# Four pairs of merge gate slabs in the last head round, with the branch splits under the last two slabs

## The edit

Four pairs of gate slabs (`AHEAD = 4`) move ahead of the merge instead of two. The last head's steps are spread over six of the eight slabs (`SPREAD = 6`). Under the other two the branch splits are placed, one `br` token for every second slab part: ScalarE makes the two high parts of a tile there, VectorE the two low parts. The merge loop runs over the four tiles that are left. The eight gate results need eight places, some of them new, and the eviction takes its place from the list. `slab_order()` and the phases follow `AHEAD`. The second block's splits stay where they were.

```diff
--- before.py
+++ after.py
@@ -39,7 +39,7 @@
 DVE_STEPS, LATE_STEPS = 26, 10
 LEAD = 2
 
-AHEAD = 2
+AHEAD, SPREAD = 4, 6
 AHEAD2 = 4
 RET_HEADS = 4
 FF2_TILES = 22
@@ -327,12 +327,13 @@
         sb_, pr, pt = head("logits", [P, T]), head("probs", [P, T]), head("probs_t", [P, T])
         nmax, lsum, rsum = [head(n, [P, NT]) for n in ("neg_max", "row_sum", "inv_sum")]
         osum, osc, ors = [head(n, [P, NT]) for n in ("osum", "osc", "ors")]
-        assert head.at <= 183 * KiB
+        assert head.at <= 176 * KiB
 
         head.at = 183 * KiB
         rawq = [head(f"raw_qkv{n}", [P, 3 + T]) for n in range(3)]
         raw_fq, raw_fk, raw_fv = [head(f"raw_{n}", [P, T]) for n in ("fq", "fk", "fv")]
-        gates_ahead = [rawq[0][:, 3:3 + T], rawq[1][:, 3:3 + T], rawq[2][:, 3:3 + T], raw_fq[:], raw_fk[:], raw_fv[:]]
+        gate_home = [at(f"gate_home{n}", [P, T], (176 + 2 * n) * KiB) for n in range(3)]
+        gates_ahead = [g[:] for g in gate_home] + [q[:, 3:3 + T] for q in rawq] + [a_out[:], raw_fq[:]]
 
         pre = Bump(80 * KiB, 112 * KiB)
         x_tok = pre("x_tok", [P, NT, D])
@@ -374,13 +375,21 @@
         LAST, places, part = [], [n for n, t in enumerate(ORDER) if is_slab(t)], 0
         for n, t in enumerate(ORDER):
             if n in places:
-                if (places.index(n) + 1) * 2 * AHEAD * KT // len(places) > part:
+                if (places.index(n) + 1) * SPREAD * KT // len(places) > part:
                     LAST.append(f"s{part // KT}.{part % KT}")
                     if part % KT == 0 and part:
                         LAST.append(f"e{part // KT - 1}")
                     part += 1
             elif t not in LATE and not is_evac(t):
                 LAST.append(t)
+        LAST.append(f"e{SPREAD - 1}")
+        for g in range((2 * AHEAD - SPREAD) * KT):
+            j, t = SPREAD + g // KT, g % KT
+            LAST.append(f"s{j}.{t}")
+            if t == 0 and j > SPREAD:
+                LAST.append(f"e{j - 1}")
+            if g % 2 == 0:
+                LAST.append(f"br{g // 2}")
         LAST.append(f"e{2 * AHEAD - 1}")
         FIRST = [t for t in ORDER if is_slab(t) or is_evac(t) or t in LATE]
         FIRST.remove("tq")
@@ -409,7 +418,7 @@
                 elif tok in stages:
                     stages[tok]()
 
-        HEAD_BANK = [0, 1, 0, 1, 0, 1, 0]
+        HEAD_BANK = [0, 1, 0, 1, 0, 1, 0, 1]
 
         def slab_bank(i, j):
 
@@ -532,19 +541,26 @@
 
         merge_g = mtmp
 
-        def branches_hi(act, rnd):
-
-            act.wait_ge(sem("branches_done"), rnd + 1)
-            for k in range(KT):
-                for hi, br in ((a_hi, br_a), (b_hi, br_b)):
-                    act.copy(hi[:, k, :], br[:, k, :]).then_inc(sem("br_hi"), 1)
-
-        def branches_lo(dve, rnd):
-            for k in range(KT):
-                for n, (hi, lo, br) in enumerate(((a_hi, a_lo, br_a), (b_hi, b_lo, br_b))):
-                    dve.wait_ge(sem("br_hi"), (rnd * KT + k) * 2 + n + 1)
-                    dve.tensor_tensor(lo[:, k, :], br[:, k, :], hi[:, k, :].bitcast(F32), ALU.subtract)\
-                        .then_inc(sem("br_lo"), 1)
+        def branch_hi(act, rnd, k):
+
+            if k == 0:
+                act.wait_ge(sem("branches_done"), rnd + 1)
+            for hi, br in ((a_hi, br_a), (b_hi, br_b)):
+                act.copy(hi[:, k, :], br[:, k, :]).then_inc(sem("br_hi"), 1)
+
+        def branch_lo(dve, rnd, k):
+            if k == 0:
+                if rnd == 0:
+                    dve.wait_ge(sem("oa"), HEADS)
+                    dve.wait_ge(sem("ob"), HEADS)
+                else:
+                    dve.wait_ge(sem("ret_out"), 2 * RET_HEADS)
+                    dve.wait_ge(sem("att_out"), 2 * RET_HEADS + 1)
+                dve.tensor_scalar(ms_col[:, 0:1], ms_col[:, 0:1], 1.0, None, ALU.mult).then_inc(sem("branches_done"), 1)
+            for n, (hi, lo, br) in enumerate(((a_hi, a_lo, br_a), (b_hi, b_lo, br_b))):
+                dve.wait_ge(sem("br_hi"), (rnd * KT + k) * 2 + n + 1)
+                dve.tensor_tensor(lo[:, k, :], br[:, k, :], hi[:, k, :].bitcast(F32), ALU.subtract)\
+                    .then_inc(sem("br_lo"), 1)
 
 
         def gates_before(rnd, m):
@@ -579,7 +595,9 @@
             merge_tiles(pe, phs, rnd, tile)
 
         def merge_act(act, phs, rnd):
-            branches_hi(act, rnd)
+            if rnd == 1:
+                for k in range(KT):
+                    branch_hi(act, 1, k)
 
             def tile(ph, i, slabs, m, ahead):
                 q = rnd * KT + m
@@ -1257,9 +1275,6 @@
                     assert step.n == RET_STEPS - (RET_NEXT if ph is ph_gates2 else 0), step.n
             ret_rounds(dve, per_round)
             step.straight(start[0] + RET_HEADS * RET_STEPS - RET_NEXT)
-            dve.wait_ge(sem("ret_out"), 2 * RET_HEADS)
-            dve.wait_ge(sem("att_out"), 2 * RET_HEADS + 1)
-            dve.tensor_scalar(ms_col[:], ms_col[:], 1.0, None, ALU.mult).then_inc(sem("branches_done"), 1)
 
         def ret_pool(pool):
             def per_round(tokens, ph, i, c):
@@ -1401,15 +1416,12 @@
             ffn_pool(pool)
 
         def after_heads_dve(dve, step):
-            dve.wait_ge(sem("oa"), HEADS)
-            dve.wait_ge(sem("ob"), HEADS)
-            dve.tensor_scalar(ms_col[:, 0:1], ms_col[:, 0:1], 1.0, None, ALU.mult).then_inc(sem("branches_done"), 1)
-            branches_lo(dve, 0)
             merge_dve(dve, (ph_merge0, ph_merge1), 0)
             out_dve(dve, ph_out1, 1, 32)
             mlp_dve(dve)
             ret_dve(dve, step)
-            branches_lo(dve, 1)
+            for k in range(KT):
+                branch_lo(dve, 1, k)
             merge_dve(dve, (ph_merge2a, ph_merge2), 1, bias_gate)
             out_dve(dve, ph_out2, 3, 48)
             ffn_dve(dve)
@@ -1826,6 +1838,8 @@
                     stages[f"E{n}"] = lambda n=n: probs(n)
                     stages[f"T{n}"] = lambda n=n: probs_t(n)
                     stages[f"O{n}"] = lambda n=n: outs(n)
+                for k in range(KT):
+                    stages[f"br{k}"] = lambda k=k: branch_hi(act, 0, k)
                 run(tokens, stages, slab, None)
 
             head_rounds(act, head_round)
@@ -1856,10 +1870,12 @@
                     step.rounds(round0_end[0], DVE_STEPS, c)
 
                 def evac(j):
-                    dst = (rawq[0], rawq[1], rawq[2], raw_fq, raw_fk, raw_fv, raw_z)[j]
+                    dst = (rawq[0], rawq[1], rawq[2], raw_fq, raw_fk, raw_fv, raw_z)[j % 7]
                     dst = dst[:, 3:3 + T] if j < 3 else dst[:]
+                    if ph is ph_gates:
+                        dst = gates_ahead[j]
                     dve.wait_ge(s_used, ph.index(ph_i, j) + 1)
-                    if c is not None and j == 5:
+                    if ph is ph_heads and c is not None and j == 5:
                         dve.wait_ge(sem("fvt_ps"), c + 1)
                     dve.tensor_tensor(dst, slab_bank(i, j)[:], r_row[:], ALU.mult).then_inc(s_taken, 1)
 
@@ -2093,6 +2109,8 @@
                           "gates1": gates1, "gates2": gates2, "cola": cola, "colb": colb, "colh": colh, "dif": dif,
                           "bd": bd, "dm": dm, "qd": qd, "fk": fk, "kpd": kpd, "vp": vp_, "kk": kk, "qk": qk, "z0": z0,
                           "xt": xt, "vk": vk, "osq": osq, "on": on_, "oa": oa}
+                for k in range(KT):
+                    stages[f"br{k}"] = lambda k=k: branch_lo(dve, 0, k)
                 for x in range(4):
                     stages[f"sl{x}"] = lambda x=x: silu(x)
                 for x in range(3):
```

## The program it belongs to

```python
u = rmsnorm(x, norm_mix_g[l])
proj = u @ w_in[l]
(gq, gk, gv, gz, ga, gb, fq, fk, fv, ff, gate_a, gate_b) = jnp.split(proj, split_idx, axis=-1)
...
o_a = gated_delta_rule_chunked(qh, kh, vh, g, beta).transpose(0, 2, 1, 3)
...
y_a = o_a.reshape(b, t, GDN_V_W).astype(x.dtype) @ w_proj_gdn[l]
...
o_b = forgetting_attention(fqh, fkh, fvh, log_f).transpose(0, 2, 1, 3)
y_b = o_b.reshape(b, t, FOX_W).astype(x.dtype) @ w_proj_fox[l]

merged = jax.nn.sigmoid(gate_a) * y_a + jax.nn.sigmoid(gate_b) * y_b
h = x + merged @ w_out[l]
```

## Where the time went without the edit

| | |
|---|---|
| time, median of 3 runs | 2041.88 us (2041.15 to 2044.11) |
| the profiled execution's own time | 2043.25 us |
| its span in the profile | 2041.5 us |
| TensorE matmul busy | 1987.9 us (97%), 11060 instructions |
| VectorE, ScalarE, GpSimd busy | 905.6, 692.3, 930.3 us |
| chain that ended last | PE 91%, DVE 5%, issue 2%, ACT 1% |
| DMA | 174.27 MB, mean 85 GB/s |

### Its profile

One profiled execution on the slowest core, in us unless ns is written; L12 is line 12 of the kernel. 1 busy time (PEld: TensorE's weight loads), 2 busy tenths in 40 slices (PEclk: granted clock), 3 DMA queues, 4 the chain that ended last, 5 costly groups with the idle time before them and its releaser, 6 DMA issues.

```text
span 2041.5 us, 29712 instructions
## 1 busy us (share of the span) xinstructions
PE 1987.9 (97%) x11060; PEld 1625.3 (80%) x11060; DVE 905.6 (44%) x1566; ACT 692.3 (34%) x1390; POOL 930.3 (46%) x711
## 2 busy tenths in 40 slices
PE   6999999999989999999999999999989999999997
PEld 5788778878768888888888788888868888888886
DVE  4666766666652122211212255666442225235143
ACT  4333333333342223322324335445342232223122
POOL 3443444344424545544444633334344556546455
PEclk9999999999999999999999999999999999999999
DMA  5121121111103343333232231122223323333332
GB/s 187 63 63 51 41 62 62 51 42 61 62 32 103 100 145 108 115 93 100 95 96 92 92 124 52 41 92 62 73 88 129 93 74 111 105 93 93 93 103 73
DMA packets 50646, 174.27 MB, mean 85 GB/s; under 512 B 6544, under 2 KB 7312, under 8 KB 50320
## 3 DMA queue, kind: packets, MB, share of 16 engines
q1 hardware_dynamic: 50432, 171.21, 26.3%
q10 hardware_dynamic: 144, 2.10, 0.3%
HBM read 169.09 MB, written 4.19 MB: 85 GB/s over the span
## 4 chain that ended last, share of the span: by engine, by line
PE 91%; DVE 5%; issue 2%; ACT 1%; DMA 0%; POOL 0%; DVEq 0%; POOLq 0%; ACTq 0%; SPq 0%
PE bank L284 26%; PE bank L286 25%; PE bank L285 25%; PE bank L1491 3%; PE bank L1480 2%; PE bank L1474 2%; PE bank L950 1%; PE bank L1673 1%; PE bank L1660 1%; PE bank L934 1%; PE bank L920 1%; DVE branch_a_lo L546 0%; DVE decay_b L1971 0%; DVE branch_b_lo L546 0%; PE bank L1557 0%
## 5 line engine op out<-in xcount | busy, mean ns | idle before, releaser
L273 POOL TENSOR_TENSOR slab_lo<-slab_raw,slab_hi 128x512 fp32r<-128x512 f32 x604 | 822.9, 1388 | 1007.5 <-ACT slab_hi L266 1007.4
L284 PE MATMUL bank<-u_hi,slab_hi 128*128 128x512 f32 x1584 | 657.5, 415 | 18.4 <-POOL slab_lo L273 13.6
L286 PE MATMUL bank<-u_hi,slab_lo 128*128 128x512 f32 x1584 | 621.3, 392 | 0.0
L285 PE MATMUL bank<-u_lo,slab_hi 128*128 128x512 f32 x1584 | 620.3, 392 | 0.0
L266 ACT CAST slab_hi<-slab_raw 128x1024 fp32r<-128x1024 f32 x302 | 313.9, 1045 | 230.9 <-PE bank L286 229.8
L284 PEld LDWEIGHTS bank<-u_hi,slab_hi 128*128 128x128 f32 x1584 | 299.4, 189 | 80.5 <-issue 18.4
L286 PEld LDWEIGHTS bank<-u_hi,slab_lo 128*128 128x128 f32 x1584 | 298.7, 189 | 64.9
L285 PEld LDWEIGHTS bank<-u_lo,slab_hi 128*128 128x128 f32 x1584 | 300.0, 189 | 53.6 <-issue 1.7
L284 PE MATMUL bank<-hidden_hi,slab_hi 128*128 128x512 f32 x432 | 168.4, 390 | 0.3
L285 PE MATMUL bank<-hidden_lo,slab_hi 128*128 128x512 f32 x432 | 168.1, 389 | 0.0
L286 PE MATMUL bank<-hidden_hi,slab_lo 128*128 128x512 f32 x432 | 168.1, 389 | 0.0
(11 more groups left out here) (337 smaller groups left out, 2718.4 us busy)
## 6 DMA issues: line engine op xcount, KB each, us to landing
slab_raw<-slabs SPq DMA_DIRECT2D x302, 512.0 KB, 3.5
residual<-x_t SPq DMA_DIRECT2D x2, 1024.0 KB, 7.1
x_tok<-x SPq DMA_DIRECT2D x1, 2048.0 KB, 12.1
residual<-x_t SPq DMA_DIRECT2D x1, 2048.0 KB, 9.1
residual_store<-residual SPq DMA_DIRECT2D x1, 2048.0 KB, 8.9
residual<-residual_store ACTq DMA_DIRECT2D x1, 2048.0 KB, 8.4
out_t<-residual SPq DMA_DIRECT2D x8, 256.0 KB, 2.1
cos_ret<-cos_r SPq DMA_DIRECT2D x1, 256.0 KB, 3.7
```

The costliest lines, as they stand in the source:

```text
L273: ins = pool.tensor_tensor(w_lo[s][:, ks, :], raw[s][:, ks, :], w_hi[s][:, ks, :].bitcast(F32), ALU.subtract)
L284: pe.matmul(bank, w_hi[s][:, k, :], x_hi[:, k, :], start=first, stop=False)
L285: pe.matmul(bank, w_hi[s][:, k, :], x_lo[:, k, :], start=False, stop=False)
L286: mm = pe.matmul(bank, w_lo[s][:, k, :], x_hi[:, k, :], start=False, stop=last)
```

## Forecast, written ahead of the run

The prediction took TensorE to bound the kernel, except in the thinned last round and the hole the splits make. It summed 3.6 + 2.2 + 3.6 - 1.8 = 7.6 us to 2034.3 us, range 2031.5 to 2037.2.

## Timing with the edit

About level: a run takes 0.38% less time than it did.

The kernel took 2035.14 us (median of 6 runs, 2034.02 to 2036.08) against 2041.65 us before (6 runs): ratio 0.9962, 95% interval 0.9951 to 0.9974, so it is 0.26% to 0.49% faster. The profiled execution took 2036.08 us with a span of 2034.3 us.

The account below looks back on a forecast made before the run.

Parts of the forecast that it names:

- The splits can be hidden: First merge tile: splits under two gate slabs give back about 2.2 us of waiting and 3.6 us of slow pace.
- A fuller last round recovers idle time: Last head round: six slabs instead of four cut TensorE's 4.3 us idle to 0.7 us, a gain of 3.6 us.
- Two more handoffs between tiles with ready gates: Merge tiles with ready gates: three handoffs instead of one, 0.9 us each with the drain, minus 1.8 us.
- The rest is dense: After the merge change: what follows is dense, so the summed 7.6 us gain reaches the kernel's end, 2034.3 us.
- The feared case: Last head's result comes late, splits still pace the first merge tile, nothing is recovered, two new handoffs stay: 2043.7 us.

## Looking back

### Why the prediction was right, and where it was off

The main cause of the gain: sixteen branch splits that stood between the last head and the merge, with TensorE waiting for them, now run under products that had to be multiplied anyway, most of them under two gate slabs, the last four low parts under the first merge products. With the splits put back behind the last gate slab, and nothing else changed, the kernel took 2040.36 us instead of 2035.14 us, and from the last head round to the next stage the trace is 6.2 us longer. The sum of the terms held (2034.3 us forecast, 2035.14 us measured); its sizes were somewhat off, and the errors nearly cancel.

- *The splits can be hidden, worth 2.2 + 3.6 us.* They were: the wait before the first merge product went from 2.27 us to none, and the first half of that tile from 9.18 to 5.44 us (617.97 to 623.41), so 6.0 us by the two traces and 6.2 us by the run that undid it. The granted clock was also low in that half, 0.81 on average and 0.50, the lower of its two levels (1.2 GHz), from 602.60 to 605.40, after the 2.27 us wait. By the trace this cost no time: before the half was over TensorE had caught up and waited for VectorE's subtractions again. TensorE, before the change:

```profile
607.44 0.50 PE L284 MATMUL bank<-branch_a_hi,slab_hi 128*128 128x512 f32 x1 [0.25 <-DVE branch_a_lo L546]
608.64 0.50 PE L284 MATMUL bank<-branch_a_hi,slab_hi 128*128 128x512 f32 x1 [0.24 <-DVE branch_a_lo L546]
609.85 0.50 PE L284 MATMUL bank<-branch_a_hi,slab_hi 128*128 128x512 f32 x1 [0.24 <-DVE branch_a_lo L546]
```

It took 1.2 us from one to the next, the time of two subtractions, and that pace cost the 3.7 us. Dense, the half ran at the full clock (2.4 GHz). The page "TensorE: Matmul & The Clock Gate" of the Trainium skill (section "What's actually happening") says that the clock follows how busy TensorE has been of late; the trace agrees, with 0.81 in the paced stretch and 1.00 when it was dense.

- *A fuller last round recovers idle time, 4.3 us less 0.7 that remains.* Here the remainder was mis-sized: 1.1 us of idle time stayed, most of it one wait of 0.9 us. By starts the round still gave 3.7 us: before, 54.2 us with four slabs (544.84 to 599.04, the last part's start and 0.68 us); after, 72.3 us with eight, of which the 32 further parts take 0.68 us each, 21.8 us, which leaves 50.5 us. So the term came out at its size although only 3.2 us of idle time went, which is in part luck: the forecast counted idle time alone, and a wait can cost more from start to start than its idle time (0.99 against 0.83 us at the handoffs below). That this makes the whole difference is not shown. With head work over four of the eight slabs, the idle time was 4.3 us again and the kernel took 2038.40 us.
- *Two more handoffs between tiles with ready gates cost 0.9 us each,* since a tile's first branch product waits until VectorE has read both results of the tile before. They did, at 0.99 us from product to product. With TensorE waiting only for the bank that it overwrites, the three handoffs went and the kernel took 2032.09 us, 3.0 us less, so each costs about 1.0 us and the two new ones took 2.0 us from the gain, not 1.8.
- *The rest is dense, so the gain reaches the end.* By the traces 3.7 + 6.0 - 2.0 = 7.7 us; 7.6 us had come back at the first product of the next stage, 7.2 us at the end of the profiled span, and 6.5 us between the medians. The last step down lies within what executions of one kernel differ by: the six of the changed kernel lie 2.1 us apart.
- *The feared case, splits still pacing the merge,* did not come: every low part was ready before its product. The last one of the first branch was ready at 621.16 us, and its products were due at 622.73, so 1.6 us were left; the last subtraction ended at 622.86 us, and its products were due at about 628.2. It is near, though. With three pairs of gate slabs instead of four, ScalarE's splits began 5.6 us after the branches were free, because a slab split ahead of them in its order waited for a buffer that was still in use; the first half of the merge tile took 15.85 us and the kernel 2049.83 us.

### What to carry to other kernels

Work of other engines that TensorE waits for is best put under products whose inputs are ready, and it is worth the whole wait. A low clock in a stretch that another engine paces adds nothing to that if TensorE catches up before the stretch ends. But check what stands ahead of it in each engine's order, above all a buffer that is not free yet. Fill a round of dependent steps with as many independent products as it has waits. When tiles lose their leading independent product, look at what the next one waits for: a shared counter that also counts another bank costs a full read at every handoff, and the profile may show it as issue.

### What was not expected of the hardware

VectorE's subtraction of two arrays in SBUF (128x512) took 0.68 us, but up to 1.7 or 1.8 us while GpSimd did its slab splits. After the change, VectorE:

```profile
618.77 0.68 DVE L562 TENSOR_TENSOR branch_b_lo<-branch_b,branch_b_hi 128x512 fp32r<-128x512 f32 x1
619.37 1.79 DVE L562 TENSOR_TENSOR branch_a_lo<-branch_a,branch_a_hi 128x512 fp32r<-128x512 f32 x1
621.09 1.77 DVE L562 TENSOR_TENSOR branch_b_lo<-branch_b,branch_b_hi 128x512 fp32r<-128x512 f32 x1
```

And GpSimd, two operations beside it, one after it, and one with VectorE idle:

```profile
619.02 1.60 POOL L273 TENSOR_TENSOR slab_lo<-slab_raw,slab_hi 128x512 fp32r<-128x512 f32 x1 [2.53 <-ACT slab_hi L266]
620.57 1.74 POOL L273 TENSOR_TENSOR slab_lo<-slab_raw,slab_hi 128x512 fp32r<-128x512 f32 x1
...
623.97 1.28 POOL L273 TENSOR_TENSOR slab_lo<-slab_raw,slab_hi 128x512 fp32r<-128x512 f32 x1
...
633.39 1.30 POOL L273 TENSOR_TENSOR slab_lo<-slab_raw,slab_hi 128x512 fp32r<-128x512 f32 x1 [8.14 <-ACT slab_hi L266]
```

GpSimd's operations took 1.60 and 1.74 us beside the slow subtractions, against 1.28 and 1.30 us without them, so the two engines delay each other. The page "SBUF — State Buffer" of the Trainium skill (section "Who interferes with whom") says that a VectorE instruction with two inputs in SBUF contends with a GpSimd instruction that reads SBUF, and that the lock on the ports they share is exclusive. The trace agrees: both engines slow down there, and the 1.1 us by which a subtraction became longer is most of one GpSimd operation. With four pairs of gate slabs ahead this cost nothing, since the splits had started early; with three pairs it made a late start worse.
